# Reordering VectorE's steps in the last stage of a transformer-like block, and loading the first weights in eight pieces

**Trace summary.** How to read it: one execution, slowest core, us unless ns; L and a number is a source line. 1 busy time by engine, 2 the same in 40 slices (tenths; PEclk the granted TensorE clock), 3 DMA queues, 4 the chain that set the end, 5 groups by cost and what they waited for, 6 DMA issues and landing times.

```text
span 1987.5 us, 26018 instructions; the slowest of 8 cores (1985.3 to 1987.5 us)
## 1 busy us (share of the span) xinstructions
PE 1930.9 (97%) x9431; PEld 919.8 (46%) x9604; DVE 693.4 (35%) x1106; ACT 577.9 (29%) x923; POOL 109.8 (6%) x232
## 2 busy tenths in 40 slices
PE   6999999999999999999999999999999999999986
PEld 2444454454444444444444444444444444444655
DVE  5751453466611222133212121211222212233875
ACT  3463554554111111133431013200330013334333
POOL 0000010111100000000000000000000000000000
PEclk8999999999999999999999999999999999999998
DMA  9853241351464555654444344453444535564213
GB/s 230 165 149 64 36 71 32 64 100 33 73 115 101 105 97 93 123 98 81 75 75 85 67 83 74 75 85 66 83 74 75 83 66 95 96 116 84 45 48 123
DMA packets 33467, 174.08 MB, mean 88 GB/s; under 512 B 3136, under 2 KB 7360, under 8 KB 18496
## 3 DMA queue, kind: packets, MB, share of 16 engines
q0 software_dynamic: 21440, 138.16, 41.7%
q1 hardware_dynamic: 11904, 34.26, 5.2%
HBM read 302.17 MB, written 8.39 MB: 156 GB/s over the span
## 4 chain that ended last, share of the span: by engine, by line
PE 94%; DMA 2%; DVE 1%; issue 1%; ACT 1%; SPq 0%; DVEq 0%; ACTq 0%
PE ps L602 50%; PE ps L355 27%; PE ps L434 6%; PE ps L647 5%; PE ps L457 2%; DMA RX<-xT 2%; PE ps L391 1%; PE ps L657 1%; PE ps L374 1%; DVE RQ L1198 0%; PE ps L467 0%; PE ps L475 0%; DVE RX L1198 0%; DVE RP L1238 0%; DVE RX L1242 0%
## 5 line engine op out<-in xcount | busy, mean ns | idle before, releaser
L602 PE MATMUL ps<-RH,RW 128*128 128x512 bf16 x2006 | 440.6, 379 | 2.2
L355 PE MATMUL ps<-RH,RW 128*128 128x512 bf16 x1753 | 393.5, 379 | 2.1
L602 PE MATMUL ps<-RP,RW 128*128 128x512 bf16 x1506 | 330.4, 379 | 1.6
L602 PEld LDWEIGHTS ps<-RH,RW 128*128 128x128 bf16 x2048 | 200.4, 98 | 241.6
L355 PEld LDWEIGHTS ps<-RH,RW 128*128 128x128 bf16 x1792 | 174.2, 98 | 204.5
L1170 DVE TENSOR_TENSOR RX<-RX,ps 128x512 f32<-128x512 f32 x160 | 110.1, 688 | 406.5 <-PE ps L602 406.5
L602 PEld LDWEIGHTS ps<-RP,RW 128*128 128x128 bf16 x1536 | 150.3, 98 | 181.2
L602 PE MATMUL ps<-RQ,RW 128*128 128x512 bf16 x1004 | 220.3, 379 | 1.1
L867 ACT ACTIVATE ps<-ps 128x512 f32<-128x512 f32 x128 | 74.5, 582 | 503.2 <-PE ps L602 503.2
L1188 DVE TENSOR_TENSOR ps<-ps,RC 128x512 f32<-128x512 f32 x128 | 89.6, 700 | 353.2 <-ACT ps L867 353.2
L1255 POOL DMA_DIRECT2D RW<-wb x135 | 72.0, 534 | 1580.0 <-PE ps L602 925.0
(11 more groups left out here) (156 smaller groups left out, 1361.1 us busy)
## 6 DMA issues: line engine op xcount, KB each, us to landing
RW<-wb POOLq DMA_DIRECT2D x111, 1024.0 KB, 9.6
RW<-wb POOLq DMA_DIRECT2D x30, 512.0 KB, 10.4
RX<-xT SPq DMA_DIRECT2D x15, 1024.0 KB, 12.7
RX<-xpT SPq DMA_DIRECT2D x8, 1024.0 KB, 18.2
outT<-RX SPq DMA_DIRECT2D x16, 384.0 KB, 2.5
RP<-wb POOLq DMA_DIRECT2D x3, 1024.0 KB, 15.5
RQ<-wb POOLq DMA_DIRECT2D x2, 1024.0 KB, 19.1
outT<-RQ SPq DMA_DIRECT2D x3, 512.0 KB, 3.0
```

What stands on the lines that cost most here:

```text
L355: ins = e.matmul(out, w3[:, c, cs], src[:, c, ts], start=c == 0, stop=c == kc - 1)
L602: ins = e.matmul(PS[b + hf][:, :], w3[:, c, (n % 2) * 128:(n % 2 + 1) * 128], src[:, c, half(hf)], start=c == 0, stop=c == 15)
```

**Timings so far.**

| what | before |
|---|---|
| median of 3 timed runs | 1988.34 us (1987.92 to 1989.14) |
| profiled execution: its own time / span of slowest core | 1989.2 us / 1987.5 us |
| TensorE matmul busy | 1930.9 us, 97% |
| VectorE, ScalarE busy | 693.4 us (35%), 577.9 us (29%) |
| TensorE busy and granted clock, 1920 to 1930 us | 3.46 of 10 us, 0.87 |
| the same, 1930 to 1940 us | 7.80 of 10 us, 0.62 |
| the same, 1960 to 1970 us | 10.00 of 10 us, 1.00 |
| final product, 128x384 on VectorE | 0.61 us each; the next one starts 0.53 us after it |
| matmuls of the first stage | first at 10.10 us; the last 48 start at 39.05 us and last 12.21 us |

**Reference program.**

```python
h = rmsnorm(x, norm_mix);  proj = h @ w_in            # first product of the kernel: the u columns
... HGRN2 mixer and chunked gMLP mixer, sigmoid-gated merge, projection w_o
hf = rmsnorm(x, norm_ffn)
x = x + jnp.square(jax.nn.relu(hf @ w_ff1)) @ w_ff2    # D_FF = 8192
# the last stage:
gate_p = jax.nn.sigmoid(rmsnorm(x, norm_ple) @ w_ple_gate)   # 2048 x 2048
x = x + gate_p * (p @ w_ple_proj)                            # 256 x 2048
return rmsnorm(x, norm_final)
```

**Patch.** On VectorE, in parts one and two the sum of squares goes behind gt2; in part three one final product goes between gt2 and xadd and the others of that step behind xadd. FINISH is spread anew: part one's 16 products over steps 19 to 31, part two's over steps 36 to 46. The third part's banks are numbered from 4, and each is waited for when its step comes, instead of all six at its start. The third part's squares have four buffers instead of two and are summed three steps behind instead of two; the second part's total and norm scale come one step earlier. The first stage's 4 MB of weights (blocks 0 and 1) are loaded in eight pieces instead of four, the later ones each behind an earlier piece of x.

```diff
--- before.py
+++ after.py
@@ -190,7 +190,7 @@
     POOL = Signal(nc, marks, "pool_done")
     CVL = Signal(nc, marks, "cv_loaded", 16)
     WL = [Signal(nc, marks, f"w_loaded{s}", 16) for s in range(NSLOT)]
-    UL = [Signal(nc, marks, f"u_loaded{p}", 16) for p in range(4)]
+    UL = [Signal(nc, marks, f"u_loaded{p}", 16) for p in range(8)]
     U2L = [Signal(nc, marks, f"u2_loaded{p}", 16) for p in range(2)]
     XL = [Signal(nc, marks, f"x_loaded{i}", 16) for i in range(9)]
     XPL = [Signal(nc, marks, f"xp_loaded{i}", 16) for i in range(8)]
@@ -283,11 +283,11 @@
     PG = [RP[:, 8192:12288], RP[:, 12288:16384], RQ[:, 0:4096], RQ[:, 4096:8192]]
     PARTS = [(0, 384), (384, 768), (768, 1024)]
     LASTOUT = [(0, 4), (4, 8), (8, 12), (12, 14), (14, 16)]
+    SQ2 = [SQ[i // 2][:, (i % 2) * 256:(i % 2 + 1) * 256] for i in range(4)]
     OUTB = RQ[:, 8192:16384].bitcast(F32)
 
-    FINISH = {t: [(t - 19, 0)] for t in range(19, 32)}
-    FINISH.update({36: [(13, 0), (14, 0)], 37: [(15, 0), (0, 1)]})
-    FINISH.update({38 + k: [(c, 1) for c in range(1 + k * 3 // 2, 1 + (k + 1) * 3 // 2)] for k in range(10)})
+    FINISH = {19 + k: [(c, 0) for c in range(k * 16 // 13, (k + 1) * 16 // 13)] for k in range(13)}
+    FINISH.update({36 + k: [(c, 1) for c in range(k * 16 // 11, (k + 1) * 16 // 11)] for k in range(11)})
     GT = [RP[:, 2048 + i * 1024:2048 + (i + 1) * 1024].bitcast(F32) for i in range(2)]
 
     ORDER = mixer_order()
@@ -367,8 +367,8 @@
         e.wait_ge(*DVE.after("consts"))
         for c in range(16):
             e.wait_ge(*DVE.after("raw", c))
-            if c % 4 == 0:
-                e.wait_ge(*UL[c // 4].after("w"))
+            if c % 2 == 0:
+                e.wait_ge(*UL[c // 2].after("w"))
             w3 = c3(slot("u", c // 8), 512)
             for n, hf in UG[:8]:
                 ins = e.matmul(PS[BANK["u", n, hf]][:, :], w3[:, c % 8, n * 128:(n + 1) * 128], RPv[:, c, half(hf)],
@@ -624,7 +624,7 @@
             if n == 0:
                 take(6)
             e.wait_ge(*ACT.after("sqp", n, 2))
-            e.matmul(PS[6][:, 0:256], ONESB, SQ[0][:, (n % 2) * 256:(n % 2 + 1) * 256], start=n == 0, stop=n == 15).then_inc(
+            e.matmul(PS[6][:, 0:256], ONESB, SQ2[n % 4], start=n == 0, stop=n == 15).then_inc(
                 *PE.on("sqp", n))
 
 
@@ -634,12 +634,9 @@
                 w3 = c3(slot("pg", j) if j < 4 else PG[j - 4], 256)
                 if s == 0 and n % 2 == 0:
                     e.wait_ge(*(loaded("pg", j) if j < 4 else PGL[j - 4].after("w")))
-                b = pair4() if s < 2 else n % 6
+                b = pair4() if s < 2 else (n + 4) % 6
                 pg = PS[b][:, 0:t1 - t0]
                 pp = PS[b + 1][:, 0:t1 - t0] if s < 2 else PS[b][:, 256:512]
-                if s == 2 and n == 0:
-                    for k in range(6):
-                        take(k)
                 take(b)
                 for c in range(16):
                     if n == 0:
@@ -660,12 +657,12 @@
                 if (n, s) == (1, 1):
                     total_part(0, 6)
                 if s == 2:
-                    if n == 2:
+                    if n == 1:
                         total_part(1, 7)
-                    if n >= 2:
-                        squares_of(n - 2)
-        squares_of(14)
-        squares_of(15)
+                    if n >= 3:
+                        squares_of(n - 3)
+        for n in (13, 14, 15):
+            squares_of(n)
 
 
     def act_program(e):
@@ -877,8 +874,8 @@
             t0, t1 = PARTS[s]
             e.wait_ge(*DVE.after("xadd", "pg", n, s))
             if s == 2:
-                to = SQ[0][:, (n % 2) * 256:(n % 2 + 1) * 256]
-                e.wait_ge(*(PE.after("sqp", n - 2) if n >= 2 else PE.after("totalp", 0)))
+                to = SQ2[n % 4]
+                e.wait_ge(*(PE.after("sqp", n - 4) if n >= 4 else PE.after("totalp", n // 2)))
             else:
                 to = SQ[s][:, 0:t1 - t0] if n else ACC[:, 512 * s:512 * s + t1 - t0]
                 e.wait_ge(*(DVE.after("accp", n - 1, s) if n >= 2 else PE.after("total", ("f2", 3), s)))
@@ -903,9 +900,9 @@
             else:
                 e.wait_ge(*PE.after("pp", n, s))
                 e.wait_ge(*DVE.after("xadd", "pg", (t - 2) % 16, (t - 2) // 16))
-                e.activation(out=gt, in_=PS[n % 6][:, 0:256], func=AF.Sigmoid).then_inc(*ACT.on("gts", n, s))
+                e.activation(out=gt, in_=PS[(n + 4) % 6][:, 0:256], func=AF.Sigmoid).then_inc(*ACT.on("gts", n, s))
             square_part(n, s)
-            if t in (17, 34):
+            if t in (17, 33):
                 rstd_part(0 if t == 17 else 1)
 
         e.activation(out=MISC[:, 3:4], in_=EPSC, func=AF.Ln).then_inc(*ACT.on("ln_table"))
@@ -1226,22 +1223,28 @@
                 e.wait_ge(*ACT.after("ht", ("f2", 3), n, 1))
                 e.scalar_tensor_tensor(out=HT[:, n, 768:1024], in0=XT[:, n, 768:1024], scalar=CV[:, C_GPLE + n:C_GPLE + n + 1],
                                        in1=RSTD[:, 768:1024], op0=ALU.mult, op1=ALU.mult).then_inc(*DVE.on("nht", n))
+            final = FINISH.get(t, ())
+            if s == 1:
+                for c, k in final:
+                    finish(c, k)
+            if s == 2 and n == 0:
+                accumulate_part(15, 1)
+            e.wait_ge(*ACT.after("gts", n, s))
+            e.wait_ge(*PE.after("pp", n, s))
+            e.tensor_tensor(out=gt, in0=gt, in1=PS[b + 1][:, 0:w] if s < 2 else PS[(n + 4) % 6][:, 256:512], op=ALU.mult).then_inc(
+                *DVE.on("gt2", n, s))
             if s < 2 and n >= 2:
                 accumulate_part(n - 1, s)
-            elif s and n == 0:
-                accumulate_part(15, s - 1)
-            if s < 2:
-                for c, k in FINISH.get(t, ()):
+            elif s == 1 and n == 0:
+                accumulate_part(15, 0)
+            elif s == 2:
+                for c, k in final[:1]:
                     finish(c, k)
-            e.wait_ge(*ACT.after("gts", n, s))
-            e.wait_ge(*PE.after("pp", n, s))
-            e.tensor_tensor(out=gt, in0=gt, in1=PS[b + 1][:, 0:w] if s < 2 else PS[n % 6][:, 256:512], op=ALU.mult).then_inc(
-                *DVE.on("gt2", n, s))
             e.wait_ge(*DVE.after("gt2", n, s))
             e.wait_ge(*ACT.after("ht", ("f2", 3), n, min(s, 1)))
             e.tensor_tensor(out=XT[:, n, t0:t1], in0=XT[:, n, t0:t1], in1=gt, op=ALU.add).then_inc(*DVE.on("xadd", "pg", n, s))
             if s == 2:
-                for c, k in FINISH.get(t, ()):
+                for c, k in final[1:]:
                     finish(c, k)
         for c in range(16):
             finish(c, 2)
@@ -1254,11 +1257,12 @@
             what, blk, n = LOADS[j]
             e.dma_start(out=c3(WS[j % NSLOT][:, 0:n], 2048), in_=c3(wb_d[blk][:, 0:n], 2048)).then_inc(*WL[j % NSLOT].on("w", j))
 
-        for p in range(4):
-            cols = slice((p % 2) * 2048, (p % 2 + 1) * 2048)
+
+        for p in range(8):
+            cols = slice((p % 4) * 1024, (p % 4 + 1) * 1024)
             if p >= 2:
-                e.wait_ge(*XL[piece_of((2, 6)[p - 2])].after("x"))
-            e.dma_start(out=WS[p // 2][:, cols], in_=wb_d[p // 2][:, cols]).then_inc(*UL[p].on("w"))
+                e.wait_ge(*XL[piece_of(2 * p - 4)].after("x"))
+            e.dma_start(out=WS[p // 4][:, cols], in_=wb_d[p // 4][:, cols]).then_inc(*UL[p].on("w"))
         e.wait_ge(*XL[piece_of(13)].after("x"))
         for p in range(2):
             cols = slice(p * 2048, (p + 1) * 2048)
```

**Effect.** Change in run time: -0.24%.

The changed kernel took 1984.01 us, median of 11 runs, against 1988.98 us for the kernel before, timed beside it. The ratio is 0.9976, with a 95% interval of 0.9966 to 0.9986: about 4.8 us faster, 2.8 to 6.8 by the interval.

The account below looks back on a forecast made before the run. VectorE was taken to set the last stage's pace from the second part on, a ScalarE-VectorE loop the third part's end, transfers the first stage until x arrives. 1988.3 - 5.2 - 0.7 = 1982.4 us, range 1979.0 to 1985.2.

Parts of the forecast that it names:

- 5.2 were counted: Last stage: third part's step 15 sigmoid at 1966.8 instead of 1972.0 us, what follows unchanged, a gain of 5.2 us.
- a gain of 0.7 was counted: First stage: smaller weight pieces asked for later let x through sooner, perhaps 1 us; counted as 0.7 us.
- VectorE's step falls from 3.13 to 2.79 us: Last stage, second part: moving the sum behind the gate product fills VectorE's waits; 2.79 us, 2.97 with two final products.
- some 4: Last stage, second part: VectorE ends the part some 4 us earlier.
- TensorE starts the third part at once: Last stage, third part: TensorE starts without standing at the boundary and without the drop to a clock of 0.62.
- 8.7 us earlier: Last stage, third part: TensorE's start comes about 8.7 us earlier, but doesn't set the end there.
- A final product between gt2 and xadd lengthens the loop to 2.3 us in eleven steps, 3 us given back: Third part: product to add grows from 0.59 to 0.34 + 0.53 us, the loop from 2.03 to 2.3; 3 us lost.
- The table loads: Last stage, ScalarE: they leave 3.2 us of lag, which before grew to 6.0 and should now shrink to about 2.
- the count that ends at 1966.8 us: Third part: step 2's sigmoid near 1937.2 us, then two steps of 2.04 and eleven of 2.32 to step 15's.
- The fear that short waits would lower the clock of the third part, at 12 us: Third part: TensorE's waits for squares lower its clock; eight steps at 3.8 instead of 2.3 us, about 1994 us total.

**Why the prediction was right, and which term was mis-sized.**

Predicted were 1982.4 us, 5.9 us less than before; measured were 1984.01 us in the median and 4.8 us less by the ratio. The direction and the main mechanism held. That the total came so near is in part luck: the last stage gave 5.8 us where 5.2 were counted, and the first stage cost 1.0 us where a gain of 0.7 was counted, and the two misses go opposite ways.

**The main cause.** The gain is all in the last stage, which became 5.8 us shorter from its first matmul to the third part's last sigmoid (143.38 to 137.58 us, mean of eight cores). Two things make it: the third part's gates are computed while VectorE still works on the second part, instead of TensorE standing 8.7 us at the boundary, and VectorE, with the waits of its step filled, ends the second part earlier. Waiting for the third part's PSUM banks one by one, with VectorE's old order, shortened the stage by 3.7 us; the new order, with all banks waited for as before, by 2.7 us; both by 5.8. The sum of 6.4 is not reached; the likely reason is that each shortens the wait that the other removes. The smaller changes of the stage (more square buffers, the earlier total of part two, the new table of final products) came with the new order and were not tried by themselves. With the last stage's changes alone the kernel took 0.9972 of the time before, and the mean span of a core fell by 5.8 us, so nothing else is needed for the gain.

**"VectorE's step falls from 3.13 to 2.79 us" was right.** It measured 2.75 us, and VectorE's last addition of the second part came 4.5 us earlier, counted from the stage's first matmul (98.8 instead of 103.3 us), where "some 4" were forecast. The sum of squares used to stand before the final product and waited 0.38 us for ScalarE's square; behind gt2 (VectorE's product of gate and projection) it doesn't wait, and it also fills the pause of 0.17 us between gt2 and xadd, the addition to x that needs its result.

**"TensorE starts the third part at once" was right, "8.7 us earlier" is not what it is worth.** The trace shows the gate at 1923.88 us, with no pause and at a clock of 1.00, where the kernel before had 0.62 from 1930 to 1940 us. But the first sigmoid of the third part can't come before ScalarE has squared the last of the second part: it moved by 7.8 us (107.74 to 99.92), of which 2.0 were given back by the last sigmoid. The granted clock has two levels (1.2 and 2.4 GHz), so 0.62 means that part of the stretch ran at the lower. It fell on all eight cores where TensorE had stood 8.7 us (the kernel before), 4.2 us (banks waited for one by one in the old order) or 3.9 to 4.0 us (new order, all banks waited for at the start).

**"A final product between gt2 and xadd lengthens the loop to 2.3 us in eleven steps, 3 us given back" was right.** The loop is sigmoid, gt2, xadd, square, next sigmoid, and it, not TensorE, sets the third part's pace. The steps took 2.30 us instead of 2.03: the final product starts 0.34 us after gt2 and xadd 0.53 us after it, instead of 0.59 us after gt2 directly. With all final products put behind xadd, the changed kernel's last stage was 3.0 us shorter again (137.58 to 134.57) and the timed ratio 0.9963. So the changed kernel leaves about 3 us of what it could have won, and fills a pause of 0.17 us for it.

**The table loads, and the count that ends at 1966.8 us, were right.** The last sigmoid came at 1966.58 us on the slowest core. In part this is chance: that core began the last stage 0.6 us later than the slowest core of the kernel before (1829.02 and 1828.43 us), and counted from there the last sigmoid came 0.8 us sooner than forecast. What follows it stayed, as forecast: 14.7 us before and 14.6 after, in the mean of the cores. From the end of step 1's square, 1933.39 us, to the next sigmoid, 1937.20 us, ScalarE needed 3.8 us for two loads of 1.28 us and two operations of the norm's scale. The Trainium skill, page "ScalarE: Activation LUTs", section "What ACT_TABLE_LOAD costs", has 1283 ns for a load, which the trace confirms, and about 1380 ns more of drain, 2.66 us a switch. The trace has no such drain: the operation behind a load starts 1.29 to 1.30 us after the load's start.

**The term that was mis-sized is the first stage: a gain of 0.7 us was counted, and it cost 1.0 us.** Loading the first 4 MB of weights in eight pieces instead of four, as the only change to the kernel before, made the mean span of a core 1.0 us longer (95% interval 0.4 to 1.6). Going back to four in the changed kernel made it 1.0 us shorter (0.7 to 1.4). With this the terms add up: 5.8 us from the last stage less 1.0 is the 4.8 us of the ratio. The argument was that smaller pieces, asked for later, let x through sooner. They do, at the beginning: x's chunk 1 was taken up 2.5 us earlier. But the DMA share is about 1.0 from 10 us until all is in, the bytes are the same, and what moved is the order: the last two pieces of weights are now requested behind chunks 8 and 10 of x, where the last one used to go behind chunk 6, and chunk 14 is taken up 0.7 us later in the mean of all profiles (46.99 against 46.26 us), after a wait that no core had with four pieces. How that becomes 1.0 us is argued, not shown. The weight requests may not be the cause, since no run moved a single piece. And the stage doesn't hang on x alone: TensorE came to its last step, the sum of x's squares, without having to wait on 11 of 24 cores with four pieces, and on 7 of 40 with eight.

**The fear that short waits would lower the clock of the third part, at 12 us, didn't come true as a cost.** The waits for single squares that come between gates, 1.2 us at most, didn't lower it. (In the kernel before one of 2.35 us did, on six of eight cores, and their last stage was no longer than that of the other two.) TensorE's wait for part two's sum of squares, 1.9 to 2.0 us, did on one core in eight. On seven cores the clock stayed at 1.00 from 1920 to 1950 us. On core 7 it was 0.83 from 1930 to 1940 us, and the 16 matmuls behind the wait took 3.51 us instead of 1.91. Its last sigmoid came 137.62 us after the stage's start, like those of the others (137.53 to 137.67), since TensorE was ahead of the sigmoids. The same happened on one core when the kernel was profiled again, and on one with four pieces.

**What to carry to other kernels.**

When engines hand small tiles round in a loop, write down the loop's start-to-start times before filling a pause: an operation put between two links delays the next link, less the pause that it fills (here 0.27 us a step, eleven times), while behind the last link it was free here. At the boundary between two parts, wait for each buffer when its turn comes, but expect from it only what the slower engines' own lag leaves. And when a phase ends with the last of many transfers, getting the first ones sooner need not help if the bytes are the same: here it went with a loss of 1.0 us. Where a difference drowns in the time of the slowest core, the mean span of all cores over the same executions may still show it.

**What the runs showed of the hardware.**

- VectorE starts an independent 128x384 operation 0.47 us after one that takes 0.55 us (1924.40 and 1924.87 us), but one that needs the other's result 0.71 to 0.73 us after it, with a pause of 0.17. The Trainium skill, page "VectorE: DVE Perf Modes", section "The DRAIN you can't avoid", says of chained operations that a semaphore after each costs nothing extra. The rows agree for raising one: both of these operations do, 0.47 us apart. They show a price for waiting on the result of the operation just before: about 0.25 us, which an independent operation between the two hides.
- The length of a pause of TensorE alone didn't tell whether the granted clock fell. After pauses of 3.9 to 4.2 us and of 8.7 us it fell on every core (16 matmuls in 2.8 to 3.6 us instead of 1.91). After pauses of 1.9 to 2.0 us it fell on 3 cores of 32, and in the kernel before, after one of 2.35 us, on six of eight. In the kernel whose only change was to wait for the third part's banks one by one it stayed up after a pause of 2.44 us on one core and fell after 2.18 us on another. What it costs depends on who sets the pace: nothing, where TensorE was ahead of the sigmoids; 0.4 to 0.5 us on three cores of that kernel, where it fell twice.
